# The rows of the first norm stored un-normed, piece by piece, and normed behind the gather

## The edit

ScalarE no longer norms `zn`. The un-normed rows are stored from `znp` in four column pieces of 256 as each is copied, three of them while `w_o` is still being projected, the last one on GpSimd behind its constants. Each row's negated mean and factor go through the same one-hots as the tables: GpSimd builds a further operand `bkF`, TensorE makes a table of 96 columns from it between the other two tables, and VectorE keeps it as `tabM` and `tabR`. After the gather, `scale_xg` computes (x + tabM) * g1 and then x * tabR + b1. Chunk 9 waits for the stored pieces and the first one-hots, chunk 10 for the third table. VectorE's steps between the tables and the first expert are put in another order.

```diff
@@ SyncE
-            sp.wait_ge(s_x1o, 16 * TT)
+            sp.wait_ge(s_x1o, 128)
             sp.wait_ge(s_oh10, 2)
             load(9)
-            sp.wait_ge(s_tabc, 2)
+            sp.wait_ge(s_tab, 3)
+            sp.wait_ge(s_tabo, 1)
             load(10)
@@ GpSimd
+            def store_z(c):
+
+                pool.wait_ge(s_zc, 3 * c + 3)
+                piece = slice(256 * c, 256 * (c + 1))
+                pool.dma_start(x1_rows[0:SEQ, piece].rearrange("(n p) d -> p n d", p=P),
+                               znp[:, c, 256:1280].rearrange("p (n d) -> p n d", n=4)).then_inc(s_x1o, 16)
+                pool.dma_start(x1_rows[SEQ:T, piece], zn[0][P - NS:P, c, :]).then_inc(s_x1o, 16)
+
+            for c in range(KT // 2 - 1):
+                store_z(c)
             pool.wait_ge(s_proj, NT)
...
             for j in range(NXG - 1):
                 gp.memset(xg[j][:, :], 0.0).then_inc(s_clr, 1)
+            store_z(KT // 2 - 1)
...
-            for m, n in enumerate(ORDER):
-                pool.wait_ge(s_x1, m + 1)
-                pool.dma_start(x1_rows[n * P:n * P + ROWS[n], :].rearrange("t (c n) -> t c n", c=4),
-                               zn[m][P - ROWS[n]:P, :, :]).then_inc(s_x1o, 16)
-            pool.wait_ge(s_x1o, 16 * TT)
+            pool.wait_ge(s_x1o, 128)
+            pool.wait_ge(s_clr, NXG)
+            pool.wait_ge(s_nr, 1)
+            for k in range(2):
+                pool.wait_ge(s_oh10, k + 1)
+                ts = slice(k * TT, (k + 1) * TT)
+                for n, val in enumerate((nb[:, :], mv[:, :, 3:4].rearrange("p t a -> p (t a)"))):
+                    ins = gp.tensor_tensor(bkF[:, ts, n, :], bkE[:, ts, :],
+                                           val.rearrange("p (t a) -> p t a", a=1).to_broadcast([P, TT, NBLK]), ALU.mult)
+                ins.then_inc(s_bkf, 1)
@@ TensorE
+            def factor_tables():
+
+                for m in range(2 * TT):
+                    if m % TT == 0:
+                        pe.wait_ge(s_bkf, m // TT + 1)
+                    for a in range(2):
+                        last = mm(bank[4][a * CAP:(a + 1) * CAP, 0:2 * NBLK], rk[:, m, :],
+                                  bkF[:, m, :, :].rearrange("p a b -> p (a b)"), start=(m == 0), stop=(m == 2 * TT - 1),
+                                  skip_group_check=True)
+                last.then_inc(s_tab, 1)
+
             for n0, n1 in ((0, 1), (1, 3)):
...
                 last.then_inc(s_tab, 1)
+                if n0 == 0:
+                    factor_tables()
@@ ScalarE
-            act.wait_ge(s_nr, 1)
-            for m in range(TT):
-                sc.activation(zn[m], zn[m], ACT.Identity, scale=mv[:, m, 3:4], bias=nb[:, m:m + 1]).then_inc(s_x1, 1)
@@ VectorE
-            v.scalar_tensor_tensor(out=nb[:, :].rearrange("p (t a) -> p t a", a=1), in0=mv[:, :, 0:1], scalar=-1.0,
-                                   in1=mv[:, :, 3:4], op0=ALU.mult, op1=ALU.mult).then_inc(s_nr, 1)
+            v.tensor_scalar(nb[:, :], mean, -1.0, None, ALU.mult).then_inc(s_nr, 1)
...
             v.tensor_scalar(tabG[:, :], bank[6][:, 0:NBLK], off[:, 0:1], None, ALU.add).then_inc(s_tabc, 1)
+            link(v.tensor_scalar(tabT[:, :], bank[6][:, 0:NBLK], off[:, 0:1], None, ALU.add))
...
+            dve.wait_ge(s_tab, 2)
+            dve.wait_ge(s_x1o, 128)
+            link(v.tensor_copy(tabM[:, :], bank[4][:, 0:NBLK]))
+            link(v.tensor_copy(tabR[:, :], bank[4][:, NBLK:2 * NBLK]))
...
-                v.tensor_tensor(x, x, g1[:, :], ALU.mult).then_inc(s_xs, 1)
+                v.scalar_tensor_tensor(out=x, in0=x, scalar=tabM[:, e:e + 1], in1=g1[:, :],
+                                       op0=ALU.add, op1=ALU.mult).then_inc(s_xs, 1)
                 dve.wait_ge(s_xs, 2 * e + 1)
-                v.tensor_tensor(x, x, b1[:, :], ALU.add).then_inc(s_xs, 1)
+                v.scalar_tensor_tensor(out=x, in0=x, scalar=tabR[:, e:e + 1], in1=b1[:, :],
+                                       op0=ALU.mult, op1=ALU.add).then_inc(s_xs, 1)
...
+            dve.wait_ge(s_l1, 64)
+            scale_xg(0)
+            dve.wait_ge(s_tab, 3)
...
+            copy_xt(0)
+            link(v.scalar_tensor_tensor(out=tabQ[:, :], in0=second, scalar=-float(FARAWAY), in1=tabT[:, :],
+                                        op0=ALU.mult, op1=ALU.add))
...
             t4 = bank[4].rearrange("p (q s) -> p q s", q=4)
-            dve.wait_ge(s_l1, 64)
-            scale_xg(0)
-            copy_xt(0)
             scale_xg(1)
```

More of the change, by code:

```diff
@@ L221, in build @@
         y2 = at("y2", [P, T], F32, oJ + 3072 + KB2)
+        tabM = at("tabM", [P, NBLK], F32, RING * SLOT + 14464)
+        tabR = at("tabR", [P, NBLK], F32, RING * SLOT + 14656)
+        bkF = at("bkF", [P, 2 * TT, 2, NBLK], F32, RING * SLOT)
         znp = at("znp", [P, 4, ZPIECE], F32, oI)
@@ L355, in build @@
         s_z, s_sd = sem("ln_stats"), sem("ln_root")
-        s_x1 = sem("x1_ready")
+        s_bkf = sem("factor_one_hots")
         s_x1o = sem("x1_stored")
@@ L1990, in _, with scale_xg, copy_xt @@
             v.tensor_copy(ovT[:, :], ovf[:, :]).then_inc(s_tabo, 1)
-            dve.wait_ge(s_tab, 2)
+            def scale_xg(e):
+                x = xg[e % NXG][:, :]
+                dve.wait_ge(s_g[e % NXG], 16 * (e // NXG + 1))
+                v.scalar_tensor_tensor(out=x, in0=x, scalar=tabM[:, e:e + 1], in1=g1[:, :],
+                                       op0=ALU.add, op1=ALU.mult).then_inc(s_xs, 1)
+                dve.wait_ge(s_xs, 2 * e + 1)
+                v.scalar_tensor_tensor(out=x, in0=x, scalar=tabR[:, e:e + 1], in1=b1[:, :],
+                                       op0=ALU.mult, op1=ALU.add).then_inc(s_xs, 1)
+            def copy_xt(e):
+                dve.wait_ge(s_xtp, e + 1)
+                if e:
+                    dve.wait_ge(s_gup, e)
+                v.tensor_copy(xt[:, :], bank[0]).then_inc(s_xte, 1)
+            dve.wait_ge(s_l1, 64)
+            scale_xg(0)
+            dve.wait_ge(s_tab, 3)
             second = bank[5][:, NBLK:2 * NBLK]
-            link(v.tensor_scalar(tabT[:, :], bank[6][:, 0:NBLK], off[:, 0:1], None, ALU.add))
             v.scalar_tensor_tensor(out=tabP[:, :], in0=second, scalar=float(FARAWAY), in1=tabT[:, :],
@@ L2006, in _ @@
             dve.wait_ge(s_tabc, 6)
-            def scale_xg(e):
-                x = xg[e % NXG][:, :]
-                dve.wait_ge(s_g[e % NXG], 16 * (e // NXG + 1))
-                v.tensor_tensor(x, x, g1[:, :], ALU.mult).then_inc(s_xs, 1)
-                dve.wait_ge(s_xs, 2 * e + 1)
-                v.tensor_tensor(x, x, b1[:, :], ALU.add).then_inc(s_xs, 1)
[L2017 to L2021, removed]
             def out_rows(e):
@@ L2112, in _ @@
                     dve.wait_ge(s_ov["g"], i * 16 + 16)
-                    v.tensor_tensor(xg[0][:, :], xg[0][:, :], g1[:, :], ALU.mult).then_inc(s_xs, 1)
+                    v.scalar_tensor_tensor(out=xg[0][:, :], in0=xg[0][:, :], scalar=tabM[:, bass.ds(i + NE, 1)], in1=g1[:, :],
+                                           op0=ALU.add, op1=ALU.mult).then_inc(s_xs, 1)
                     dve.wait_ge(s_xs, i * 2 + 2 * NE + 1)
-                    v.tensor_tensor(xg[0][:, :], xg[0][:, :], b1[:, :], ALU.add).then_inc(s_xs, 1)
+                    v.scalar_tensor_tensor(out=xg[0][:, :], in0=xg[0][:, :], scalar=tabR[:, bass.ds(i + NE, 1)], in1=b1[:, :],
+                                           op0=ALU.mult, op1=ALU.add).then_inc(s_xs, 1)
                     dve.wait_ge(s_xtp, i + NE + 1)
```

## The computation

```python
  mix = (sigmoid(gate_lru) * rec + sigmoid(gate_attn) * att) @ w_o
  x1  = LayerNorm(alpha * x + mix)
  y   = LayerNorm(alpha * x1 + HierMoE(x1))   (top-1 of 4 expert groups, then top-2 of 8 experts in that group)

def layer_norm(x, g, b):
    xf = x.astype(jnp.float32)
    mu = jnp.mean(xf, axis=-1, keepdims=True)
    var = jnp.mean(jnp.square(xf - mu), axis=-1, keepdims=True)
    return ((xf - mu) * lax.rsqrt(var + LN_EPS) * g + b).astype(x.dtype)

    def expert_block(args):
        xi, e = args
        h = jax.nn.silu(xi @ w_gate[e]) * (xi @ w_up[e])
        return h @ w_down[e]
```

## Where the time went without the edit

| what | value |
|---|---|
| median of three runs | 1018.78 us (1017.86 to 1018.85) |
| the profiled execution's own time, and its span | 1018.46 us, 1016.7 us |
| busy share: TensorE, VectorE, ScalarE, GpSimd | 89%, 53%, 27%, 22% |
| DMA share and rate, 495 to 515 us | 0.95 to 1.04, 368 to 414 GB/s |
| DMA share and rate, 515 to 520 us | 0.56, 193 GB/s |
| norming of `zn` by ScalarE (L1454), five ops together | 5.77 us, from 499.18 |
| chain of waits, DMA of the rows to `x1_half` | 13.70 us, from 505.24 |
| VectorE op on 128x512 with a table column as scalar (L2028) | mean 751 ns, x32 |
| tail: DMA share and TensorE clock, 990 to 1017 us | 0.14, 0.80 |

### Profiler output for the unedited kernel

One profiled execution on the slowest core, in us unless ns is written; L12 is line 12 of the kernel. 1 busy time (PEld: TensorE's weight loads), 2 busy tenths in 40 slices (PEclk: granted clock), 3 DMA queues, 4 the chain that ended last, 5 costly groups with the idle time before them and its releaser, 6 DMA issues.

```text
span 1016.7 us, 15190 instructions
## 1 busy us (share of the span) xinstructions
PE 902.2 (89%) x5943; PEld 621.1 (61%) x5943; DVE 536.8 (53%) x1174; ACT 272.1 (27%) x521; POOL 222.7 (22%) x267
## 2 busy tenths in 40 slices
PE   7999999989999999999549999999788887878884
PEld 7899999888899999999523333333233332323331
DVE  5765867675555645443552455555443444444443
ACT  4766544444354422212401111111101011010101
POOL 1000300000000010030320344444333333333333
PEclk9999999989999999999859999999999999999997
DMA  7434623112212323349588999999999999999991
GB/s 237 165 85 83 182 84 148 63 42 84 77 50 84 66 74 102 100 159 418 212 343 354 420 413 415 416 413 417 415 418 417 416 419 414 418 416 416 417 381 41
DMA packets 92202, 261.64 MB, mean 257 GB/s; under 512 B 35083, under 2 KB 65943, under 8 KB 71714
## 3 DMA queue, kind: packets, MB, share of 16 engines
q1 hardware_dynamic: 77650, 241.07, 61.4%
q0 software_dynamic: 14480, 19.59, 5.5%
HBM read 263.87 MB, written 31.15 MB: 290 GB/s over the span
## 4 chain that ended last, share of the span: by engine, by line
PE 49%; DMA 20%; SPq 17%; DVE 8%; ACT 3%; issue 2%; POOL 0%; POOLq 0%; DVEq 0%; ACTq 0%
PE ps L868 32%; SPq L529 14%; DMA slot<-in_w_up 10%; PE ps L1172 5%; DMA ff_half<-xg,tabP 4%; PE ps L1200 3%; DMA xg<-x_half,tabG 2%; SPq L532 2%; DMA pb<-ff_half,tabL 1%; PE ps L989 1%; DMA x_half<-znp 1%; PE ps L999 1%; PE ps L965 1%; DVE hL L1609 1%; DMA raw<-in_w_in 1%
## 5 line engine op out<-in xcount | busy, mean ns | idle before, releaser
L1172 PE MATMUL ps<-slot,xt 128*64 128x512 f32 x512 | 237.0, 612 | 42.7 <-DMA slot<-in_w_up 41.9
L1173 PE MATMUL ps<-slot,xt 128*64 128x512 f32 x512 | 237.4, 612 | 0.0
L1172 PEld LDWEIGHTS ps<-slot,xt 128*64 128x64 f32 x512 | 67.8, 140 | 183.2 <-issue 138.1
L868 PE MATMUL ps<-xTh,wh 128*128 128x260 f32 x688 | 143.2, 290 | 0.0
L868 PE MATMUL ps<-xTh,rawL 128*128 128x260 f32 x688 | 139.6, 285 | 0.0
L868 PE MATMUL ps<-xTl,wh 128*128 128x260 f32 x688 | 139.6, 285 | 0.0
L1200 PE MATMUL ps<-slot,hT 128*64 128x512 f32 x512 | 120.5, 612 | 13.9 <-issue 12.6
L1528 DVE TENSOR_TENSOR rawL<-raw,wh 128x1024 fp32r<-128x1024 f32 x68 | 84.1, 1241 | 67.2 <-ACT wh L1272 67.1
L868 PEld LDWEIGHTS ps<-xTh,wh 128*128 128x128 f32 x688 | 107.2, 191 | 7.0 <-issue 6.3
L868 PEld LDWEIGHTS ps<-xTl,wh 128*128 128x128 f32 x688 | 107.3, 191 | 0.0
L868 PEld LDWEIGHTS ps<-xTh,rawL 128*128 128x128 f32 x688 | 107.2, 190 | 0.0
(11 more groups left out here) (348 smaller groups left out, 1481.0 us busy)
## 6 DMA issues: line engine op xcount, KB each, us to landing
slot<-in_w_gate SPq DMA_DIRECT2D x63, 1024.0 KB, 29.5
slot<-in_w_up SPq DMA_DIRECT2D x63, 1024.0 KB, 32.8
slot<-in_w_down SPq DMA_DIRECT2D x31, 2048.0 KB, 34.1
raw<-in_w_in SPq DMA_DIRECT2D x18, 1024.0 KB, 5.1
raw<-in_w_in SPq DMA_DIRECT2D x16, 256.0 KB, 4.5
raw<-in_w_lru_out SPq DMA_DIRECT2D x4, 1024.0 KB, 5.2
raw<-in_w_attn_out SPq DMA_DIRECT2D x16, 256.0 KB, 4.6
raw<-in_w_o SPq DMA_DIRECT2D x4, 1024.0 KB, 5.9
```

Of the source, the lines that this page charges most:

```text
L868: last = mm(out_of[:, a, 0:HT], w[:, k, :], x[:, k, a * HT:(a + 1) * HT], start=(k == 0 and n == 0), stop=(k == KT - 1 and n == 2))
L1172: mm(out[0:CAP, :], tokens, w[:, q, :], start=start, stop=stop)
L1173: last = mm(out[CAP:P, :], tokens, w[:, 4 + q, :], start=start, stop=stop)
```

## Forecast, written ahead of the run

Stored rows bound the first expert's start, then saturated DMA from chunk 11. Scaling 4.3 us earlier, less 0.4 to 0.7 taken back, puts chunk 11 some 3.8 us earlier: 1015.0 us, range 1012.9 to 1017.5.

## Measured

New time over old: 0.9954, so close to no change.

The changed kernel takes 1013.37 us (median of 7, 1012.40 to 1016.05) where the kernel before took 1018.78 us in the same session (median of 7, 1017.86 to 1019.75). The ratio is 0.9954, with a 95% interval of 0.9941 to 0.9967: 0.46% faster, 4.7 us.

What follows compares the result with a forecast made beforehand.

Steps and rivals of the forecast that it cites:

- The end follows chunk 11 of the weights: From chunk 11's issue at 536.36 us the DMA engines are saturated, so an earlier chunk 11 counts in full.
- The landing of the rows bound the first gather: Before expert 0: index table ready at 515.66 us, gather waits for rows until 519.92; last piece should land by 512.
- What holds the gather next: Before the first gather: four GpSimd products, about 0.8 us each, end near 516.4; gather goes at 516.6 instead of 519.92.
- The gather's flight: First gather to its scaling: some 6 us, not 7, as only chunk 9 competes; scaling starts near 522.6, 4.3 us earlier.
- From the scaling to chunk 11: Behind the first gather: two heavier operations and three table writes take back 0.4 to 0.7 us.
- Chunk 10: Weights chunk held to the third table: goes 1.5 us later, still inside the DMA slack.
- The rival, that the longer scaling eats the gain: Over 32 experts: scaling grows 690 to 751 ns per operation, 4 us, plus waits; time 1021 us; slower given 0.05.

## Looking back

### Why the prediction was right, and where its steps were off

The kernel is faster because the first gather no longer waits for 2.1 MB of normed rows to land, and because the chunk of weights ahead of it has a longer start: it goes 2.65 us earlier and takes 4.53 us instead of 7.04 to the scaling of its data. Times inside two executions are counted here from the issue of chunk 6 of the weights, where the two are already 0.83 us apart. With all four pieces stored behind the projection, and the norming still behind the gather, the time was that of the kernel before (ratio 1.0001): the rows landed no earlier than there (chunk 9, which waits for them, at 26.14 us against 25.71), and GpSimd's new products and a slowed VectorE operation put further steps behind them. With the pieces stored early but the gather held for 3.6 us it was 1021.16 us (ratio 1.0017).

- **The end follows chunk 11 of the weights: right.** From its issue to the end the kernel before took 480.3 us, the changed one 479.8, and five variants of it with one edit each 479.6 to 480.1. With chunk 11 alone held by 3.49 us, the end of the trace came 3.3 us later, and the time was 1016.77 us.
- **The landing of the rows bound the first gather: right.** The gather's wait of 13.97 us is gone. The last piece was to land by 512 us and had landed at 510.9, 1.4 us before the first of GpSimd's new products started. What was stored during the projection held up no matmul: TensorE was busy for all 40 us from 450 to 490.
- **What holds the gather next: the wrong holder.** Four GpSimd products were to end at 516.4 us and to let it go at 516.6. They took 0.58 to 0.75 us each and ended at 514.72. What the gather awaited was VectorE's index table, ready at 515.47; the gather followed 0.97 us later, and before it followed the landed rows (13.70 us after 505.24) by 0.98. The prediction had left 0.2 us for that gap. The issue came at 516.44 and looks right, but by luck: the two errors nearly cancelled, and the whole execution was 0.83 us ahead by then. Counted from chunk 6 the gather came 0.67 us later than forecast, and the index table 0.64 us later than before, as VectorE's small operations were slowed beside the GpSimd products. So the term was 2.65 us, not 3.3.
- **The gather's flight: mis-sized, and for another reason.** It was put at some 6 us instead of 7, because chunk 10 would no longer compete with it, and measured 4.53. This is the largest error of the sum, 1.5 us to the good. With chunk 9 issued only 0.88 us ahead of the gather, and chunk 10 still 3.3 us behind it, the flight was 7.13 us: what shortens it is the head start of chunk 9, which the rows, landed early, let go 4.9 us sooner.
- **From the scaling to chunk 11: about right in the sum.** The prediction had 0.4 to 0.7 us taken back, and 0.32 was (9.72 us against 9.40). But the costs named for it were not what cost. From scaling to the first gate-up it took 3.31 us against 3.38; the loss was in the gate-up, 6.41 us to chunk 11 against 6.02, as TensorE ran longer at its lower clock.
- **VectorE's new order: a term left out.** The prediction counted small extra work on VectorE and gave the order no price. With the old order put back alone the first scaling came 2.2 us later and chunk 11 1.2 us, because a table operation fell beside GpSimd's fills of its buffers and took 2.38 us. The time was 1016.95 us (ratio 0.9972, 0.9959 to 0.9986), whose interval still overlaps that of the changed kernel.
- **Chunk 10: wrong, without effect.** It was to come 1.5 us later; counted from chunk 6 it came at 27.27 us against 27.16. The table of the rows' means and factors took 2.69 us of TensorE, not 3.47, and the third table 1.82, as TensorE was at full clock by then.
- **The rival, that the longer scaling eats the gain: it did not happen.** The longer scaling operations were to set the pace of the experts, up to 1021 us. They did grow, 0.75 us against 0.69, but the time behind chunk 11 did not: from 536 to 960 us the DMA share is 1.01 before and 1.02 after, at 415 and 417 GB/s.

In sum chunk 11 was forecast 3.8 us earlier and came 4.84: the flight gave 1.5 us more, the gather's start 0.7 less, and the stretch behind it 0.2 more. The time went down by 5.4 us by the medians, 4.7 by the ratio. The forecast of 1015.0 us was 1.6 us above the median, 1.0 of it in this sum; by the ratio's interval (1012.8 to 1015.4 us) it is not clear of the noise. That the trace is another 0.5 us shorter behind chunk 11 was not explained by any run.

### What to carry to other kernels

Where the end follows a saturated stream, count every gain as the moment at which the stream can start, and look there for the transfer that stands in the way: storing bytes earlier pays only if they go where the DMA has room, since here 4 us of earlier issue into a full DMA moved the landing not at all. This small gather's flight was a matter of what had been issued just ahead of it; 2 MB issued 0.9 us ahead cost 2.6 us over the same 2 MB issued 3.2 us ahead. When an edit delays one step, look whether the steps behind it now fall beside another engine's work: in two of the runs a small VectorE operation took over 2 us there. And when a wait falls away, write down every signal that its successor still needs, with the time between the last of them and its start (here 0.97 us), before naming the next holder.

### What the runs showed of the hardware

VectorE was held up beside GpSimd in two ways. Beside the GpSimd products, a VectorE product of 240 columns took 0.68 us and two comparisons of 5 columns 0.55 and 0.51. The same three took 0.41, 0.16 and 0.17 us in the kernel before, and also in the run with all four pieces stored behind the projection, where the products come 6 us later. One of the GpSimd products took 0.75 us instead of 0.59. The timeline of the changed kernel, and that of the run with all pieces stored late:

```profile
512.32 0.59 POOL L741 TENSOR_TENSOR bkF<-bkE,nb 128x240 f32<-128x240 f32 x1 [11.66 <-DVE bk L1995]
512.49 0.68 DVE L1995 TENSOR_TENSOR bk<-bkE,tokv 128x240 f32<-128x240 f32 x1
...
513.09 0.55 DVE L1998 TENSOR_TENSOR w<-w 128x5 f32<-128x5 f32 x1
...
513.68 0.51 DVE L1999 TENSOR_TENSOR w<-w 128x5 f32<-128x5 f32 x1
```

```profile
512.50 0.41 DVE L1994 TENSOR_TENSOR bk<-bkE,tokv 128x240 f32<-128x240 f32 x1
512.83 0.16 DVE L1997 TENSOR_TENSOR w<-w 128x5 f32<-128x5 f32 x1
```

The other way showed with VectorE's old order put back: a `tensor_scalar` on 48 columns took 2.38 us instead of 0.19, from 520.43 to 522.81, while GpSimd filled four buffers, from 520.82 to 522.77. With all pieces stored late another `tensor_scalar`, on 16 columns, took 2.08 us instead of 0.17, from 525.23 to 527.31, beside the same four fills:

```profile
525.35 0.54 POOL L790 MEMSET xg<- 128x512 f32 x1
525.81 1.46 POOL L792 MEMSET pb<- 128x512 f32 x3
```

The 128x512 scaling ran beside the same fills in the changed kernel (520.97 to 521.72 us, fills from 520.49 to 522.42) in 0.75 us, as it does elsewhere.

The Trainium skill, "SBUF — State Buffer", section "Who interferes with whom", says that a VectorE instruction with two SBUF inputs contends with a GpSimd instruction that reads SBUF, not with one that only writes it. These traces agree: the products read and slowed a VectorE product, the fills only write and left the scaling alone. The same section says that a VectorE instruction in a mode that uses two ports, which `tensor_scalar` can enter, contends with GpSimd, and that the one that issues first has the shared ports for its whole instruction while the other blocks. These traces agree that such an operation can be held by fills, and differ in two things: it was held over four fills in a row and not over one, of 0.55 us, and by the traces it began 0.39 us (0.12 in the second case) before the first of them, though it was the one that waited.

TensorE's clock did not rise at a fixed distance from the first gate-up, expert 0's first large product. Windows of the changed kernel, TensorE's granted clock third from the end of each line:

```profile
514.00:516.00 2.00, 2.00 (x34) 2.00 (x32) 1.79 (x8) 0.00 (x0) 0.72 (x2) 0.50 0.78 258
516.00:518.00 2.00, 2.00 (x52) 2.00 (x50) 1.87 (x7) 0.00 (x0) 1.32 (x1) 0.97 0.98 410
...
520.00:522.00 2.00, 0.00 (x0) 0.00 (x0) 1.00 (x2) 0.00 (x0) 2.00 (x5) 1.00 0.87 267
...
524.00:526.00 2.00, 1.72 (x4) 0.53 (x6) 1.83 (x7) 0.00 (x0) 0.28 (x1) 0.50 1.01 420
...
528.00:530.00 2.00, 2.00 (x6) 0.47 (x4) 0.00 (x0) 0.00 (x0) 0.00 (x0) 0.55 0.71 151
530.00:532.00 2.00, 2.00 (x12) 0.70 (x10) 0.00 (x0) 0.00 (x0) 0.00 (x0) 1.00 0.26 68
```

The added factor table closes the gap between the table matmuls, and the clock went from 0.5 (1.2 GHz) to 1.0 (2.4 GHz) at about 516 us, where it stayed at 0.50 until after 534 us before the change. It was back at 0.5 when the gate-up began at 524.28, and rose 5.5 us into it. In the run with chunk 9 held to 0.88 us ahead of the gather, and in the one with VectorE's old order, gate-up began 2.4 to 2.8 us later by the count from chunk 6 but needed only 5.1 to 5.2 us to release chunk 11 instead of 6.41. The windows in which the clock rose, of the changed kernel, of the one with chunk 9 held and of the one with the old order:

```profile
529.00:530.00 1.00, 1.00 (x4) 0.23 (x2) 0.00 (x0) 0.00 (x0) 0.00 (x0) 0.61 0.45 109
```

```profile
531.00:532.00 1.00, 1.00 (x8) 0.39 (x6) 0.00 (x0) 0.00 (x0) 0.00 (x0) 0.88 0.82 203
```

```profile
530.00:531.00 1.00, 1.00 (x6) 0.28 (x4) 0.00 (x0) 0.00 (x0) 0.00 (x0) 0.94 0.02 6
```

A mean of 0.61 over a window in which the clock went from 0.5 to 1.0 puts the rise near 529.8 us, and the other two near 531.2 and 530.1. Counted from chunk 6 that is the same moment in all three, 37.4 to 37.5 us, whether the gate-up had begun 5.5, 2.8 or 3.0 us earlier; why it is the same was not tested. So about half of such a delay was given back by the clock in these two traces. With the gather held for 3.6 us it was not: there the gate-up came 7.25 us later, the clock rose at 43.3, and chunk 11 came 6.61 us later.
